# Six row buffers and a later weight order in the first stage, and attention's side units spaced by their evictions

**Trace summary.** How to read it: one execution, slowest core, us unless ns; L and a number is a source line. 1 busy time by engine, 2 the same in 40 slices (tenths; PEclk the granted TensorE clock), 3 DMA queues, 4 the chain that set the end, 5 groups by cost and what they waited for, 6 DMA issues and landing times.

```text
span 1305.0 us, 25985 instructions; the slowest of 8 cores (1293.7 to 1305.0 us)
## 1 busy us (share of the span) xinstructions
PE 1160.1 (89%) x8898; PEld 599.2 (46%) x8898; DVE 706.6 (54%) x1316; ACT 731.1 (56%) x1167; POOL 329.3 (25%) x438
## 2 busy tenths in 40 slices
PE   1668998999839889999998899999999999999997
PEld 1445554444314445555554544444444444444443
DVE  2697542144443645445431079788888888842232
ACT  2567652343439778889897856655555555521111
POOL 4466430011121322331111022134333333310000
PEclk9589998999959999999998999999999999999999
DMA  9843200100010000100006047323323422123322
GB/s 210 181 130 116 80 17 18 41 2 1 0 33 2 10 26 26 34 26 2 3 2 130 4 149 234 110 50 59 64 49 51 71 50 49 26 81 114 112 102 107
DMA packets 28734, 83.95 MB, mean 64 GB/s; under 512 B 3168, under 2 KB 6112, under 8 KB 28348
## 3 DMA queue, kind: packets, MB, share of 16 engines
q1 hardware_dynamic: 18032, 60.21, 14.5%
q0 software_dynamic: 10576, 22.09, 10.6%
HBM read 86.55 MB, written 16.78 MB: 79 GB/s over the span
## 4 chain that ended last, share of the span: by engine, by line
PE 74%; DVE 12%; issue 6%; DMA 4%; ACT 2%; POOL 1%; DVEq 0%; SPq 0%; ACTq 0%; POOLq 0%
PE ps L931 23%; PE ps L955 12%; PE ps L756 9%; PE ps L846 9%; PE ps L871 6%; PE ps L718 3%; DMA xt<-xp 2%; PE ps L695 2%; PE ps L697 2%; PE ps L813 2%; DVE QT L1313 1%; DVE h L1340 1%; PE ps L806 1%; DVE tq L1311 1%; DVE tq L1312 1%
## 5 line engine op out<-in xcount | busy, mean ns | idle before, releaser
L1075 ACT ACTIVATE PT<-ps 128x1024 bf16<-128x1024 f32 x320 | 295.4, 1049 | 49.2 <-PE ps L846 46.0
L931 PE MATMUL ps<-nT,wup 128*128 128x512 bf16 x1408 | 308.0, 378 | 1.7 <-DVE acc L1363 1.7
L931 PEld LDWEIGHTS ps<-nT,wup 128*128 128x128 bf16 x1408 | 134.8, 97 | 163.6 <-issue 2.2
L1124 ACT ACTIVATE acc<-ps,vecs 128x512 f32<-128x512 f32 x176 | 127.6, 776 | 134.5 <-PE ps L931 134.5
L846 PE MATMUL ps<-QT,KT 96*128 96x512 bf16 (+6 forms) x672 | 190.5, 372 | 3.4 <-ACT PT L1075 0.6
L1361 DVE SCALAR_TENSOR_TENSOR acc<-ps,vecs,acc 128x510 f32<-128x510 f32 x176 | 130.9, 744 | 40.5 <-ACT acc L1124 40.4
L955 PE MATMUL ps<-wdn,actT 128*128 128x512 bf16 x704 | 152.1, 379 | 0.0
L871 PEld LDWEIGHTS ps<-Vt,PT 128*128 128x128 bf16 (+1 forms) x2496 | 110.0, 98 | 85.4 <-issue 55.4
L653 POOL TENSOR_TENSOR actT<-sg,acc 128x510 bf16<-128x510 f32 x88 | 95.6, 1086 | 195.0 <-ACT sg L1131 191.1
L871 PE MATMUL ps<-Vt,PT 128*128 128x65 bf16 (+1 forms) x2496 | 131.8, 195 | 12.2 <-DVE ohal L1273 4.1
L1363 DVE SCALAR_TENSOR_TENSOR acc<-ps,vecs,acc 128x510 f32<-128x510 f32 x176 | 131.7, 748 | 18.3
(11 more groups left out here) (163 smaller groups left out, 1390.2 us busy)
## 6 DMA issues: line engine op xcount, KB each, us to landing
xt<-xw SPq DMA_DIRECT2D x32, 512.0 KB, 3.6
wup<-wup POOLq DMA_DIRECT2D x22, 512.0 KB, 5.3
xt<-xp SPq DMA_DIRECT2D x16, 512.0 KB, 7.8
h_spill<-h SPq DMA_DIRECT2D x16, 512.0 KB, 3.8
h1r<-h_spill SPq DMA_DIRECT2D x16, 512.0 KB, 4.0
out<-outs SPq DMA_DIRECT2D x15, 512.0 KB, 2.9
wdn<-wdn POOLq DMA_DIRECT2D x22, 256.0 KB, 5.9
wst<-wout SPq DMA_DIRECT2D x16, 256.0 KB, 2.6
```

The source lines that it names most:

```text
L931: mm = e.matmul(ps[:, b0 + z, :], wups[j % 4][:, kc, z * 128:(z + 1) * 128], nT2[:, kc, k, 0:SEG], start=(kc == 0), stop=(kc == 7))
L1075: e.activation(PTs[g % 3][:nk, 0:w], ps[:nk, b0:b0 + 2, :].rearrange("p b c -> p (b c)")[:, 0:w], AF.Exp, scale=SCALE).then_inc(s_exp, 1)
L1124: e.activation(accs[m % 3][z][:], ps[:, up_bank(m) + z, :], AF.Identity, bias=vecs[:, V_FB + cc:V_FB + cc + 1], scale=vecs[:, V_FW + cc * ...
```

**Old kernel.**

| what | value |
|---|---|
| median of 3 runs | 1305.34 us |
| profiled execution, its time and its span | 1306.82 us, 1305.0 us |
| spans of the 8 cores | 1293.7 to 1305.0 us |
| busy share: PE, DVE, ACT, POOL | 89%, 54%, 56%, 25% |

**Computes.**

```python
n = rms_norm(h, mix_norm_g)
z = n @ w_in                       # columns: GLU value | GLU gate | c_q | c_kv | k_r
u = a * sigmoid(gate)
u = causal_depthwise_conv(u, conv_w, conv_b)          # 31 taps
u = silu(layer_norm(u, conv_ln_g, conv_ln_b))
q = rms_norm(c_q, q_norm_g) @ w_uq                    # 8 heads
kv = rms_norm(c_kv, kv_norm_g) @ w_ukv                # keys without position, values
q_rot, k_rot = rope(q_rot), rope(k_r)
o = block_causal_attention(qf, kf, v, chunk_id)
h = h + concat(rms_norm(u), rms_norm(o)) @ w_out
h = h + (silu(conv3(n2 @ w_up)_g) * conv3(n2 @ w_up)_val) @ w_down
out = rms_norm(h, final_norm_g)
```

**Patch.** Three more row buffers are laid over `swT`, which is first written in the second stage, so that six take turns. GpSimd asks only for the latent columns of `win` before its first step; the query columns follow in its step 4, the eight parts for the gated unit in steps 6 to 13, and the attention projections in steps 20 to 24. VectorE no longer waits for `vecs` at its start but in step 4, where the diagonals begin (one step later than before), and `gq` has a semaphore of its own. In attention, the side units are spaced by a count of the operations that empty them (1 for values and for a halo query, 2 for keys, 3 for other queries) rather than by their number.

```diff
-    xts = [A.up("xt%d" % i, [128, D]) for i in range(3)]
+    xts = [A.up("xt%d" % i, [128, D]) for i in range(2)]
...
+    A.lo = mark_swT
+    xts += [A.up("xt%d" % (2 + i), [128, D]) for i in range(4)]
+    NX = len(xts)
...
+    def evictions(un):
+        return 1 if un[0] == "V" or (un[0] == "Q" and un[2] < 0) else 2 if un[0] == "K" else 3
+
     def spread(us, extra):
-        out, done = [], 0
+        out, done, g, spent = [], 0, 0, 0
         ng = sum(x[0] == "G" for x in us)
-        g = 0
+        total = sum(evictions(x) for x in extra)
...
-                while done < len(extra) and done * ng < len(extra) * g:
+                while done < len(extra) and spent * ng < total * g:
                     out.append(extra[done])
+                    spent += evictions(extra[done])
                     done += 1
...
# SyncE
-            if b >= 3:
-                e.wait_ge(s_nb, b - 2)
+            if b >= NX:
+                e.wait_ge(s_nb, b - NX + 1)
...
-            if b == 1:
+            if b == 2:
                 e.dma_start(gkv[:], gkv_d.ap()).then_inc(s_gains, 16)
                 e.dma_start(csk[:], csk_d.ap()).then_inc(s_gains, 16)
-            if b == 2:
+            if b == 3:
                 e.dma_start(vecs[:], vecs_d.ap()).then_inc(s_vecs, 16)
-                e.dma_start(gq[:], gq_d.ap()).then_inc(s_gains, 16)
+            if b == 5:
+                e.dma_start(gq[:], gq_d.ap()).then_inc(s_gq, 16)
...
# GpSimd, ahead of its steps
-        e.dma_start(win[:, :, 1024:1408], ...).then_inc(s_wq, 16)
-        for kc in range(8):
-            e.dma_start(win[:, kc, 0:1024], ...).then_inc(s_wglu, 16)
-        for kc in range(3):
-            e.dma_start(wuq[:, kc, :], ...).then_inc(s_w3, 16)
-        for kc in range(2):
-            e.dma_start(wk[:, kc, :], ...).then_inc(s_w3, 16)
-            e.dma_start(wv[:, kc, :], ...).then_inc(s_w3, 16)
...
# GpSimd, at the end of its step t
+            if t == 4:
+                e.dma_start(win[:, :, 1024:1408], ...).then_inc(s_wq, 16)
+            if 6 <= t < 14:
+                e.dma_start(win[:, t - 6, 0:1024], ...).then_inc(s_wglu, 16)
+            if 20 <= t < 23:
+                e.dma_start(wuq[:, t - 20, :], ...).then_inc(s_w3, 16)
+            if 23 <= t < 25:
+                e.dma_start(wk[:, t - 23, :], ...).then_inc(s_w3, 16)
+                e.dma_start(wv[:, t - 23, :], ...).then_inc(s_w3, 16)
...
# VectorE
-        e.wait_ge(s_vecs, 16)
...
-            if t >= 3:
-                for d in range(5 * (t - 3), min(124, 5 * (t - 2))):
+            if t == 4:
+                e.wait_ge(s_vecs, 16)
+            if t >= 4:
+                for d in range(5 * (t - 4), min(124, 5 * (t - 3))):
```

More of the change, by code:

```diff
@@ L253, in build @@
     s_gains = sem("gains_loaded")
-    s_x = [sem("x_loaded%d" % i) for i in range(3)]
+    s_gq = sem("gq_loaded")
+    s_x = [sem("x_loaded%d" % i) for i in range(NX)]
     s_diag = sem("diag_built")
@@ L493, in sp_program @@
         for b, (src, row, nb, r0, g, kcol, wcol, ck, cq) in enumerate(B1):
-            if b >= 3:
-                e.wait_ge(s_nb, b - 2)
+            if b >= NX:
+                e.wait_ge(s_nb, b - NX + 1)
             if b >= 1:
-                e.dma_start(xts[b % 3][:nb], src.ap()[row:row + nb, :]).then_inc(s_x[b % 3], 16)
-            if b == 1:
+                e.dma_start(xts[b % NX][:nb], src.ap()[row:row + nb, :]).then_inc(s_x[b % NX], 16)
+            if b == 2:
                 e.dma_start(gkv[:], gkv_d.ap()).then_inc(s_gains, 16)
                 e.dma_start(csk[:], csk_d.ap()).then_inc(s_gains, 16)
-            if b == 2:
+            if b == 3:
                 e.dma_start(vecs[:], vecs_d.ap()).then_inc(s_vecs, 16)
-                e.dma_start(gq[:], gq_d.ap()).then_inc(s_gains, 16)
+            if b == 5:
+                e.dma_start(gq[:], gq_d.ap()).then_inc(s_gq, 16)
         for (s, v) in END1:
@@ L559, in pool_program @@
         e.dma_start(win[:, :, 1408:1696], win_d.ap()[:, :, 1408:1696], max_dma_last_dim=8192).then_inc(s_wkv, 16)
-        e.dma_start(win[:, :, 1024:1408], win_d.ap()[:, :, 1024:1408], max_dma_last_dim=8192).then_inc(s_wq, 16)
-        for kc in range(8):
-            e.dma_start(win[:, kc, 0:1024], win_d.ap()[:, kc, 0:1024], max_dma_last_dim=8192).then_inc(s_wglu, 16)
-        for kc in range(3):
-            e.dma_start(wuq[:, kc, :], wuq_d.ap()[:, kc, :], max_dma_last_dim=8192).then_inc(s_w3, 16)
-        for kc in range(2):
-            e.dma_start(wk[:, kc, :], wk_d.ap()[:, kc, :], max_dma_last_dim=8192).then_inc(s_w3, 16)
-            e.dma_start(wv[:, kc, :], wv_d.ap()[:, kc, :], max_dma_last_dim=8192).then_inc(s_w3, 16)
         e.wait_ge(s_mhalf, 1)
@@ L585, in pool_program @@
                 e.tensor_tensor(stat1[:nb, 3 * b + 2:3 * b + 3], stat1[:nb, 3 * b + 1:3 * b + 2], mhalf[:nb, 0:1], ALU.pow).then_inc(s_xrc, 1)
+            if t == 4:
+                e.dma_start(win[:, :, 1024:1408], win_d.ap()[:, :, 1024:1408], max_dma_last_dim=8192).then_inc(s_wq, 16)
+            if 6 <= t < 14:
+                e.dma_start(win[:, t - 6, 0:1024], win_d.ap()[:, t - 6, 0:1024], max_dma_last_dim=8192).then_inc(s_wglu, 16)
+            if 20 <= t < 23:
+                e.dma_start(wuq[:, t - 20, :], wuq_d.ap()[:, t - 20, :], max_dma_last_dim=8192).then_inc(s_w3, 16)
+            if 23 <= t < 25:
+                e.dma_start(wk[:, t - 23, :], wk_d.ap()[:, t - 23, :], max_dma_last_dim=8192).then_inc(s_w3, 16)
+                e.dma_start(wv[:, t - 23, :], wv_d.ap()[:, t - 23, :], max_dma_last_dim=8192).then_inc(s_w3, 16)
         for (s, v) in END1:
@@ L1016, in act_stage1 @@
                 nb = B1[b][2]
-                e.wait_ge(s_x[b % 3], 16 * (b // 3 + 1))
+                e.wait_ge(s_x[b % NX], 16 * (b // NX + 1))
                 if b >= 1:
                     e.wait_ge(s_xsq, b)
-                e.activation(junk[:nb], xts[b % 3][:nb], AF.Square, scale=D ** -0.5, accum_out=stat1[:nb, 3 * b + 0:3 * b + 1]).then_inc(s_xsq, 1)
+                e.activation(junk[:nb], xts[b % NX][:nb], AF.Square, scale=D ** -0.5, accum_out=stat1[:nb, 3 * b + 0:3 * b + 1]).then_inc(s_xsq, 1)
     def act_stage2(e):
@@ L1180, in dve_stage1 @@
                     if n == 0:
-                        e.wait_ge(s_gains, 16 * 3)
+                        e.wait_ge(s_gains, 16 * 2)
                     e.wait_ge(s_urc, n + 1)
@@ L1200, in dve_stage1 @@
                     else:
+                        if k == 0:
+                            e.wait_ge(s_gq, 16)
                         if k >= 2:
@@ L1221, in dve_stage1 @@
                     e.wait_ge(s_ptr, b - 1)
-                e.scalar_tensor_tensor(nbs[b % 2][:nb], xts[b % 3][:nb], stat1[:nb, 3 * b + 2:3 * b + 3], gin[:nb], ALU.mult, ALU.mult).then_inc(s_nb, 1)
-            if t >= 3:
-                for d in range(5 * (t - 3), min(124, 5 * (t - 2))):
+                e.scalar_tensor_tensor(nbs[b % 2][:nb], xts[b % NX][:nb], stat1[:nb, 3 * b + 2:3 * b + 3], gin[:nb], ALU.mult, ALU.mult).then_inc(s_nb, 1)
+            if t == 4:
+                e.wait_ge(s_vecs, 16)
+            if t >= 4:
+                for d in range(5 * (t - 4), min(124, 5 * (t - 3))):
                     i, k = d // 31, d % 31
```

**Forecast.** The prediction took the first 105 us as a fill bounded by full DMA engines up to 60 us, then VectorE. It summed 1305 - 17 (fill) - 2 (attention) = 1286 us, with 1278 to 1297 us in 8 of 10 cases.

**Outcome.** Faster: a run takes 1.5% less time than it did.

The changed kernel takes 1285.53 us (median of 4 runs, 1282.98 to 1287.0), against 1304.92 us before on the same chip: a ratio of 0.9851, 95% interval 0.9826 to 0.9875. The spans of the 8 cores, 1293.7 to 1305.0 us before, are 1275.7 to 1281.1 us after.

A forecast was written before the change was run, and what follows sets the result against it.

The forecast's parts named there:

- the weights' traffic: First stage: weights took 35 us of full DMA; moving attention's projections later puts 9.6 us of DMA later.
- 17 us from the fill: First stage: TensorE's gated product comes forward from 105.46 us to 88, moving the end by the same amount.
- 2 us from attention: Attention: spacing side units by evictions removes part of some 10 us of waits, counted as a gain of 2 us.
- The product that it placed at 88 us: First stage: TensorE's first gated product, at 105.46 us before, was taken to start at 88 us.
- normed near 57: First stage: block 12 of the rows, landing near 54 us by DMA, is normed near 57 us.
- eight more steps of 3.5 us: First stage: after block 12's norming, eight steps at VectorE's 3.5 us a block give about 87 us.
- By DMA, block 12 ... lands near 54 us: First stage: block 12 needs 13 blocks (22 us), constants (5 us) and `win` (25 us) moved, so lands near 54 us.
- With `vecs` no longer in the way, VectorE can begin at about 9 us: Kernel start: the landing of `vecs` held VectorE until 19 us; without that wait it begins at about 9 us.
- By VectorE alone the gated product could start near 82 us: First stage: with VectorE's work as the only limit, TensorE's gated product could start near 82 us.
- The fear that ScalarE's exponentials, nearly as full, would eat the gain: Attention: ScalarE's exponentials are nearly as full where waits shrink; only 2 us of gain was counted.
- The slower way that was named: First stage: GpSimd's late weight requests delay its reciprocal roots and gated weights land late, about 8 us over, 1313 us; slower 0.04.

**Why the prediction was right, and where its reasons were not.**

**The main cause is the number of row buffers.** The first stage is a fill that ends when TensorE starts on the gated unit; an earlier first gated product brings the convolution forward with it (18.1 and 17.5 us). Putting six buffers in place of three in the old kernel, with nothing else changed, brought that product from 100.1 to 84.0 us, and the whole change brought it to 82.0. With all of the change but three buffers it stood at 91.4 us. The prediction gave the gain to the weights' traffic, and this is the step that failed.

**The sum.** It said 17 us from the fill and 2 us from attention, 1286 us; measured were 18.1 and 4.4 us on the mean core and 1285.5 us in time. The product that it placed at 88 us, which is the second gated one, came at 87.95 us on the slowest core. The number was right for the wrong reason, and that it fits so closely is luck. The sum behind it passes through block 12 of the rows, "normed near 57", because its transfer was thought to end at 54 us; the block was normed from 57.1 us on, though its rows had been squared at 48.6 us. From there "eight more steps of 3.5 us" make 85 us, not the 87 that are written.

**The step that failed: "By DMA, block 12 ... lands near 54 us".** It added up the DMA time of everything asked for up to then (rows 22, constants 5, the weights `win` 25 us), as if the engines worked the requests off in one line, the weights ahead of the rows. ScalarE's square of block 12, the first work on its rows, in the two kernels, core 0, start and length in us, before:

```profile
67.33 1.06 ACT L1020 ACTIVATE junk<-xt 128x1024 bf16<-128x1024 f32 x1 [2.20 <-DMA xt<-xp]
```

and after:

```profile
48.63 1.05 ACT L1030 ACTIVATE junk<-xt 128x1024 bf16<-128x1024 f32 x1
```

After the change it begins at 48.6 us with no wait for the rows at all. And the changed kernel with all weights asked for first again had the first gated product at 83.2 us: 35 us of DMA time for weights cost 1.2 us. What had filled the DMA engines before was in large part weights that were not needed yet, and they could fill them because no more than three row buffers could be on order. From 20 to 40 us the weights' queue had a share of 78.6% and the rows' 29.1%; with six buffers and nothing else changed it was 49.8% and 56.2%, and what the rows' queue moved went from 1.91 to 3.79 MB.

**What was there in its place: the round trip of a buffer.** With three buffers a block can be asked for only when the one three places before it is normed. A block took 7.8 us to land, and from its landing to the end of its norming lie ScalarE's square, GpSimd's two short operations and VectorE's 1.28 us: 3.9 us where the old chain of work shows it first (29.3 to 33.2 us), 6.2 us where it shows it next (42.9 to 49.1 us). An estimate from these: (7.8 + 3.9) / 3 = 3.9 us a block, or 4.7 us with the longer one; blocks 3 to 12 were squared from 29.48 to 67.33 us, 4.2 us apart. With six buffers the same sum is (10.6 + 3.9) / 6 = 2.4 us, or 2.8 us, below the 3.6 us that the other engines need, so the buffers no longer set the pace. The kernel with three buffers and late weights shows the turn by itself: its chain of work still had landings of 8.6, 6.0 and 5.6 us right behind the norming that had freed the buffer, and ScalarE waited 41.5 us for rows although the DMA share was 0.88 from 20 to 40 us and 0.75 from 40 to 60 us.

**"With `vecs` no longer in the way, VectorE can begin at about 9 us".** It did, at 9.7 us, once it no longer waited for the constants `vecs`, but the step is worth little: with the wait put back alone the first gated product came at 86.4 us instead of 82.0, since the latent columns of `win` land only at 20.7 us. (That kernel asked for `vecs` one block of rows later than the old one, so even 4.4 us may be too much.) **"By VectorE alone the gated product could start near 82 us"** named a limit that is nearly there, but 6 us too early, since it means the second product, at 87.95 us: with the rows in time VectorE is busy 18.6 and 19.0 of 20 us from 40 to 80 us, and a block takes 3.6 us. Taking the diagonals out of its early steps moved the first gated product only to 80.5 us, though, so something else lies close behind VectorE. What it is was not isolated. TensorE's granted clock, which from 40 to 60 us was 0.59 on the slowest core before and 1.00 after, was not tested apart either.

**Late weights and the free start are not useless, they are second.** With three buffers kept they brought the product from 100.1 to 91.4 us; on top of six buffers they bring 2.0 us. The gains do not add. Both cut the same waits for rows: ScalarE's went from 49.5 us before to 41.5 us with the late weights and the free start alone, and to 15.5 us with the buffers too (core 0, first 110 us). How the 8.7 us divide between weights and start was not measured.

**Attention.** The mechanism was right, products that wait less for VectorE to empty the one PSUM bank they share, and the size too small: 4.4 us instead of 2. Putting the old spacing back alone took attention from 365.0 to 369.6 us. The fear that ScalarE's exponentials, nearly as full, would eat the gain was wrong: the idle time before them in the profile fell from 49 to 40 us. The change also made a wait of its own. VectorE empties a query in three operations, and where they stand ahead of the scaling of a finished head slot, TensorE waits for the scaling (timeline of the kernel after):

```profile
437.90 0.69 DVE L1324 TENSOR_TENSOR tq<-ps,ropeq 32x512 f32<-32x512 f32 x1 [1.13 <-PE ps L823]
438.62 0.70 DVE L1325 TENSOR_TENSOR tq<-ps,ropeq 32x512 f32<-32x512 f32 x1
439.34 0.68 DVE L1326 CAST QT<-ps 64x512 bf16<-64x512 f32 x1
...
439.95 0.17 DVE L1289 RECIPROCAL rden<-ps 128x4 f32<-128x4 f32 x1
440.22 0.42 DVE L1291 TENSOR_TENSOR otok<-ps,rden 128x256 bf16<-128x256 f32 x1
...
440.79 0.41 PE L881 MATMUL ps<-Vt,PT 128*128 128x65 bf16 x8 [2.20 <-DVE otok L1291]
```

The 2.2 us at the end of the last line are lost behind the query's 2.1 us. Such waits sum to 7.9 us after the change and 2.7 us with the old spacing (core 0).

**The slower way that was named**, late weight requests that hold up GpSimd's roots and land too late, did not happen. GpSimd's requests for the gated weights cost about 0.6 us each, and TensorE waited for `win` only once, 3.1 us for the latent columns.

**What to carry to other kernels.**

When an engine waits for a load again and again, count the round trip first: landing time plus the work until the buffer is free, divided by the number of buffers, against the pace of the slowest engine. A full DMA share does not say that the wanted transfers are held up by volume; it may be full of others because too few of the wanted ones are out (here the rows' queue moved 1.91 MB from 20 to 40 us with three buffers and 3.79 MB with six, while the engines were as full). And a total that meets the forecast does not show which part of a change earned it: here one part alone had 16 of 18 us.

**What the runs showed of the hardware that was not expected.**

The DMA engines moved 205 GB/s from 20 to 40 us before and 253 GB/s after, at a busy share of 1.08 and 1.07, so a share near 1 did not mean that nothing more could be moved. How many bytes a full share moved depended on what was moved: the weights, cast from f32 to bf16 on the way, took 35 us of full share for 4.79 MB as written, in 4240 packets; rows and constants took 61 us for 18.96 MB, in 5648 packets; so 7.3 and 3.2 us a megabyte. Whether the cast or the smaller packets made the difference was not tested. With more row requests out, the rows' queue took a larger part of the same share: 56.2% instead of 29.1% from 20 to 40 us, with the buffers alone changed.

With six buffers in place of three and nothing else changed, a row block's median landing time grew from 7.5 to 10.1 us, and that of the gated weights' pieces from 29.8 to 42.6 us (core 0): both took longer, and the rows did not stand behind the weights.
